# Attention bias rows: two thirds split into a rounded part and a rest, and the prompt pairs' convolution steps cut in pieces

### What does this kernel compute?

```python
s_loc = jnp.einsum('bnqhd,brnkhd->bhnqrk', q_row, k_blk).astype(jnp.float32) * ATTN_SCALE + bias[None]
s_loc = jnp.where(col_valid[:, :, None, :], s_loc, MASK_VALUE)
s_ctx = jnp.einsum('bnqhd,bphd->bhnqp', q_row, ctx_k).astype(jnp.float32) * ATTN_SCALE
p = jax.nn.softmax(jnp.concatenate([s_loc, s_ctx], axis=-1), axis=-1)
...
mu = jnp.mean(u, axis=-1, keepdims=True)
var = jnp.mean(jnp.square(u - mu), axis=-1, keepdims=True)
u = (u - mu) * lax.rsqrt(var + LN_EPS) * ln_g + ln_b
```

### Which lines change?

GpSimd copies the identity to the format fp32r, and for the bias groups 0 and 2 it makes a rounded copy (`high`) and the rest (`low`), in parts of the tiles `yh` and `yl` that are free at that time. For the heads of these groups the bias comes into PSUM by two products of the rounded format in place of one in f32; group 1 stays as it was. The semaphore `s_cc` counts the two splits too. The centring of the convolution (four tiles) is done at one tile in each of four rounds of VectorE's loop, in place of four tiles in one; the squares are made in two instructions of two tiles, in two rounds of ScalarE's loop. The fillers ahead of the step X0 are three in place of four.

```diff
@@ -219,7 +219,7 @@
 
 
 STEP_BUSY = {(-1, "tr"): 3, (-1, "A"): 1, (-1, "Nt"): 2,
-             (0, "X0"): 4, (0, "T0"): 2, (0, "T1"): 2, (0, "T2"): 2}
+             (0, "X0"): 3, (0, "T0"): 2, (0, "T1"): 2, (0, "T2"): 2}
 SHIFT = dict(ZU=-1, QMq=-1, QMms=-1, QM=-1, S0=-1, S1=-1, O=-1, OL0=-1, OL1=-1, OS=-1, F0=-2, F1=-2, F1a=-2, F1b=-2, F2=-2, Fb=-2, k0b=0, out=0)
 SHIFT["in"] = 0
 SHIFT["bon"] = SHIFT["AV"] = 0
@@ -367,6 +367,14 @@
 
         third = HA // 3 * 6 * GRID
         Bm = [carve(ring, at, HA // 3, 6, GRID)[0] for at in (0, third, 2 * PIECE)]
+        split = {0: (yh[:, 6:10], [yh[:, 10:14]]), 2: (yl[:, 10:14], [yh[:, 14:16], yl[:, 14:16]])}
+        ident_r = asp[:, 7 * HW:7 * HW + P]
+
+        def bias_parts(h):
+            high, low = split[h // 4]
+            n = 4 // len(low)
+            return high[:, h % 4], low[h % 4 // n][:, h % n]
+
         cv, o = carve(ring, 2 * third, 768)
         assert o <= 2 * PIECE
         ckT, o = carve(ring, 2 * PIECE + third, 6, P)
@@ -781,6 +789,17 @@
             bias_rows(pool, 0, 1)
             pool.wait_ge(s_blk, P_OUT)
             pool_tt = nc.gpsimd.tensor_tensor
+
+            nc.gpsimd.tensor_copy(ident_r, ident)
+            for n_, g in enumerate((0, 2)):
+                pool.wait_ge(s_Bmask, n_ + 1)
+                high, low = split[g]
+                rows = Bm[g].rearrange("p h r c -> p h (r c)")
+                link(nc.gpsimd.tensor_copy(high, rows))
+                n = 4 // len(low)
+                for k, part in enumerate(low):
+                    last = pool_tt(part, rows[:, n * k:n * k + n], high[:, n * k:n * k + n].bitcast(F32), ALU.subtract)
+                last.then_inc(s_cc, 1)
             root(stat[:, 40:43])
             pool.wait_ge(s_root, roots[0])
             for t in range(3):
@@ -799,10 +818,10 @@
                     pool_tt(xmc[:, LEVELS * d + l, :].rearrange("p (i g n) -> p i g n", i=2, n=2 << l), *both, ALU.add)
             pool_tt(idc, ident[:, 0:CHUNK], ident[:, CHUNK:P], ALU.add)
             pool_tt(s2c[:, 0], consts[:, C_SAME2:C_SAME2 + CHUNK], consts[:, C_SAME2 + CHUNK:C_SAME2 + P], ALU.add).then_inc(s_cc, 1)
-            pool.wait_ge(s_cc, 1)
+            pool.wait_ge(s_cc, 3)
             pool_tt(s2c[:, 1], s2c[:, 0], m4c[:, 1, 0, :], ALU.mult)
             pool_tt(s2c[:, 0], s2c[:, 0], m4c[:, 0, 0, :], ALU.mult).then_inc(s_cc, 1)
-            pool.wait_ge(s_cc, 2)
+            pool.wait_ge(s_cc, 4)
             idb = idc.unsqueeze(1).broadcast_to([P, HH, CHUNK])
             pool.wait_ge(s_grow, 1)
             for g in range(2):
@@ -1028,7 +1047,7 @@
             def cached(b):
                 if b == 0:
                     pe.wait_ge(s_cache, 32)
-                    pe.wait_ge(s_ccen, 1)
+                    pe.wait_ge(s_ccen, BT)
                 else:
                     pe.wait_ge(s_ckc, b)
                 for i in range(3):
@@ -1042,7 +1061,7 @@
                 last.then_inc(s_knt, 1)
 
             def conv_var():
-                pe.wait_ge(s_csq, 1)
+                pe.wait_ge(s_csq, 2)
                 pe.wait_ge(s_ckc, 2)
                 for t in range(BT):
                     last = mm(ps[0:1, 5, 0:CW], consts[:, C_MEAN:C_MEAN + 1], csq[:, t, :], start=(t == 0), stop=(t == BT - 1))
@@ -1066,7 +1085,10 @@
                 if m >= 2:
                     pe.wait_ge(s_ex, 2 * m - 2)
                 if t == 1 and i % 2 == 0:
-                    pe.wait_ge(s_Bmask, (1, 3, 3)[i // 2])
+                    if i == 2:
+                        pe.wait_ge(s_Bmask, 3)
+                    else:
+                        pe.wait_ge(s_cc, 1 + i // 4)
                 if t == 1 and i == 0:
                     pe.wait_ge(s_ckc, 2)
                 banks = (0, 1) if m % 2 == 0 else (6, 7)
@@ -1076,7 +1098,13 @@
                         mm(ps[:, b, 0:P], qkT[r, i, toks(t)], qkT[r, 6 + i, 0:P], start=True, stop=True).then_inc(s_sc, 1)
                 else:
                     for k, b in enumerate(banks):
-                        mm(ps[:, b, 0:2 * P], ident, Bm[i // 2][:, 2 * (i % 2) + k, 4 - 2 * t:8 - 2 * t, :].rearrange("p r c -> p (r c)"), start=True, stop=False)
+                        near = slice((4 - 2 * t) * GRID, (8 - 2 * t) * GRID)
+                        if i // 2 == 1:
+                            mm(ps[:, b, 0:2 * P], ident, Bm[1].rearrange("p h r c -> p h (r c)")[:, 2 * (i % 2) + k, near], start=True, stop=False)
+                        else:
+                            high, low = bias_parts(2 * i + k)
+                            mm(ps[:, b, 0:2 * P], ident_r, high[:, near], start=True, stop=False)
+                            mm(ps[:, b, 0:2 * P], ident_r, low[:, near], start=False, stop=False)
                     for r, b in zip(rows, banks):
                         mm(ps[:, b, 0:2 * P], qkT[r, i, toks(t)], qkT[r, 6 + i, P:TOK], start=False, stop=True)
                     for r, b in zip(rows, banks):
@@ -1353,7 +1381,7 @@
                     turn(2 * m - 2)
                     turn(2 * m - 1)
                 if m == NP - 1:
-                    pe.wait_ge(s_cc, 2)
+                    pe.wait_ge(s_cc, 4)
                     pe.wait_ge(s_ex, 2 * m)
                     rwkv_step(-1, "lora", 0)
                 if m == NP:
@@ -1703,10 +1731,9 @@
                 if m == NP:
                     rwkv_step(-1, "exps", 0)
                     rwkv_step(-1, "eT", 0)
-                if m == 3:
-                    ac.wait_ge(s_ccen, 1)
-                    AC(csq, cbuf, ACT.Square).then_inc(s_csq, 1)
                 if m in (3, 4):
+                    ac.wait_ge(s_ccen, BT)
+                    AC(csq[:, 2 * m - 6:2 * m - 4, :], cbuf[:, 2 * m - 6:2 * m - 4, :], ACT.Square).then_inc(s_csq, 1)
                     cached(m - 3)
 
             ac.wait_ge(s_G, 32)
@@ -2041,11 +2068,10 @@
             link(V.tensor_scalar(scol, modcol[:, 4 * KT:5 * KT, :], 1.0, None, ALU.add))
             link(V.tensor_tensor(scol, scol, n2, ALU.mult))
             link(V.tensor_copy(modcol[:, 5 * KT:6 * KT, :], vcol[:, 0, 32 + 5 * KT:32 + 6 * KT].unsqueeze(2).broadcast_to([P, KT, 2])))
-            def conv_center():
-                dv.wait_ge(s_cmean, 1)
-                for t in range(BT):
-                    last = V.tensor_tensor(cbuf[:, t, :], cbuf[:, t, :], ps[:, 5, 0:CW], ALU.subtract)
-                last.then_inc(s_ccen, 1)
+            def conv_center(t):
+                if t == 0:
+                    dv.wait_ge(s_cmean, 1)
+                V.tensor_tensor(cbuf[:, t, :], cbuf[:, t, :], ps[:, 5, 0:CW], ALU.subtract).then_inc(s_ccen, 1)
 
             def conv_row():
                 dv.wait_ge(s_cvar, 1)
@@ -2255,12 +2281,12 @@
                 if u >= 5 and u % 2 == 1:
                     result((u - 5) // 2)
                 if u == len(ATT) + 1:
-                    dv.wait_ge(s_cc, 2)
+                    dv.wait_ge(s_cc, 4)
                     dv.wait_ge(s_G, 32)
                     dv.wait_ge(s_out, 32)
                     rwkv_step(-1, "b", 0)
-                if u == 4:
-                    conv_center()
+                if 2 <= u < 2 + BT:
+                    conv_center(u - 2)
                 if u == 12:
                     conv_row()
                 if u == 14:
```

### What did one profiled run look like?

One profiled execution on the slowest core, in us unless ns is written; L12 is line 12 of the kernel. 1 busy time (PEld: TensorE's weight loads), 2 busy tenths in 40 slices (PEclk: granted clock), 3 DMA queues, 4 the chain that ended last, 5 costly groups with the idle time before them and its releaser, 6 DMA issues.

```text
span 2108.6 us, 41423 instructions
## 1 busy us (share of the span) xinstructions
PE 2042.1 (97%) x17750; PEld 1800.5 (85%) x17750; DVE 1204.3 (57%) x2074; ACT 737.1 (35%) x1298; POOL 231.6 (11%) x385
## 2 busy tenths in 40 slices
PE   5999999999999999999999999999999999999997
PEld 3579999876677877788999999999999998887886
DVE  2337757866768786545555455555546544445544
ACT  3232222223555544224423233332332333333333
POOL 1000000002255453100000000000000000000001
PEclk9999999999999999999999999999999999999999
DMA  9998868665010100743444444444444446343341
GB/s 359 356 347 297 289 226 291 220 229 178 1 39 4 31 12 26 280 138 137 149 167 150 137 165 154 142 153 160 145 143 168 135 139 240 121 138 122 122 138 60
DMA packets 204648, 342.85 MB, mean 163 GB/s; under 512 B 14462, under 2 KB 138164, under 8 KB 202353
## 3 DMA queue, kind: packets, MB, share of 16 engines
q1 hardware_dynamic: 192960, 301.20, 41.5%
q0 software_dynamic: 11504, 39.00, 5.0%
HBM read 332.62 MB, written 10.31 MB: 163 GB/s over the span
## 4 chain that ended last, share of the span: by engine, by line
PE 89%; DVE 4%; DMA 2%; ACT 2%; issue 1%; POOL 1%; SPq 0%; DVEq 0%; ACTq 0%; POOLq 0%
PE ps L906 25%; PE ps L907 25%; PE ps L908 25%; PE ps L949 2%; DMA ring<-in_w_mod_dram 2%; PE ps L1140 1%; PE ps L1148 1%; PE ps L1131 1%; PE ps L1265 1%; PE ps L1158 0%; PE ps L1207 0%; PE ps L919 0%; PE ps L1079 0%; POOL w_mix L752 0%; PE ps L1093 0%
## 5 line engine op out<-in xcount | busy, mean ns | idle before, releaser
L1872 DVE TENSOR_TENSOR w_split<-ring,w_split 128x1024 fp32r<-128x1024 f32 (+1 forms) x392 | 476.6, 1218 | 538.8 <-ACT w_split L1517 537.6
L1517 ACT ACTIVATE w_split<-ring 128x1024 fp32r<-128x1024 f32 (+1 forms) x392 | 411.4, 1052 | 840.3 <-PE ps L908 763.9
L906 PE MATMUL ps<-h_split,w_split 128*128 128x384 f32 x1776 | 595.9, 336 | 0.7 <-DVE h_split L2331 0.7
L908 PE MATMUL ps<-h_split,w_split 128*128 128x384 f32 x1776 | 593.4, 334 | 0.0
L907 PE MATMUL ps<-h_split,w_split 128*128 128x384 f32 x1776 | 593.4, 334 | 0.0
L906 PEld LDWEIGHTS ps<-h_split,w_split 128*128 128x128 f32 x1776 | 333.4, 188 | 8.3 <-issue 7.8
L907 PEld LDWEIGHTS ps<-h_split,w_split 128*128 128x128 f32 x1776 | 333.4, 188 | 0.0
L908 PEld LDWEIGHTS ps<-h_split,w_split 128*128 128x128 f32 x1776 | 333.4, 188 | 0.0
L906 PE MATMUL ps<-w_split,h_split 128*128 128x512 f32 (+1 forms) x528 | 200.2, 379 | 0.3 <-DVE w_split L1872 0.2
L907 PE MATMUL ps<-w_split,h_split 128*128 128x512 f32 (+1 forms) x528 | 196.1, 371 | 0.0
L908 PE MATMUL ps<-w_split,h_split 128*128 128x512 f32 (+1 forms) x528 | 196.0, 371 | 0.0
(11 more groups left out here) (424 smaller groups left out, 2559.4 us busy)
## 6 DMA issues: line engine op xcount, KB each, us to landing
ring<-in_w_up_dram SPq DMA_DIRECT2D x88, 1024.0 KB, 4.8
ring<-in_w_in_dram SPq DMA_DIRECT2D x46, 1024.0 KB, 7.5
ring<-in_w_down_dram SPq DMA_DIRECT2D x44, 1024.0 KB, 5.5
ring<-in_w_mod_dram SPq DMA_DIRECT2D x64, 512.0 KB, 7.4
ring<-in_w_mod_dram SPq DMA_DIRECT2D x32, 1024.0 KB, 5.9
arena<-in_w_mod_dram POOLq DMA_DIRECT2D x32, 512.0 KB, 5.5
ring<-in_w_out_dram SPq DMA_DIRECT2D x16, 1024.0 KB, 5.8
consts<-in_w_mod_dram POOLq DMA_DIRECT2D x64, 256.0 KB, 4.5
```

The source lines that it names most:

```text
L906: mm(o_, lh, rh, start=start, stop=False)
L908: return mm(o_, ll, rh, start=False, stop=stop)
L1517: AC(wh[k % SPLITS][:, 0:width(n)], arrived(n), ACT.Copy).then_inc(s_hi, 1)
L1872: V.tensor_tensor(wl[k % SPLITS][:, 0:w], arrived(n), wh[k % SPLITS][:, 0:w].bitcast(F32), ALU.subtract).then_inc(s_lo, 1)
```

### How fast was the old version?

| what | value |
|---|---|
| time, median of 3 runs | 2112.06 us (2111.35 to 2114.25) |
| profiled execution: its own time | 2110.43 us |
| profiled execution: span | 2108.6 us |
| granted TensorE clock, mean | 0.995 |
| TensorE busy in the span | 2042.1 us (97%) |
| VectorE, ScalarE, GpSimd busy | 57%, 35%, 11% |
| prompt pairs, 510.55 to 528.50 us: TensorE, VectorE, ScalarE, GpSimd busy | 15.49, 12.26, 12.12, 0.00 us |
| latent pairs, 528.50 to 577.47 us: TensorE, VectorE, ScalarE, GpSimd busy | 44.78, 35.17, 28.28, 10.98 us |

### What was expected?

The prediction took the attention stage's chain of waits through the latent pairs' bias products as the bound: 2.3 + 0.27 + 0.3 = about 2.9 us off 2112.06, so 2109.2 us, between 2106.3 and 2111.5.

### Faster or slower?

Run time stayed within half a per cent, up by 0.19%.

The changed kernel takes 2116.07 us (median of 20 runs, 2113.04 to 2120.32), the kernel before 2111.44 us (20 runs beside them, 2107.91 to 2116.60). The ratio is 1.0019 with a 95% interval of 1.0013 to 1.0025: slower by 4.0 us (0.0019 x 2111.44), between 2.7 and 5.3 us, where a gain of 2.9 us was forecast. The two medians by themselves lie 4.6 us apart.

A forecast was written before the change was run, and what follows sets the result against it.

The forecast's parts named there:

- GpSimd is idle then: Attention stage: GpSimd splits two groups from 511 us, done near 524 us, ahead of the first latent pair at 528.5 us.
- VectorE has the same work: Prompt pairs: four centring steps, 1.91 us in one block, are spread; with the halved squares this wins some 0.3 us.
- The way to the other side: GpSimd's SBUF access slows VectorE, the split lands after 528.5 us, first latent pair waits 5 us: 2114.5 us; slower 0.09.
- The bias products: Latent pairs: two products cost 0.24 us instead of 0.86 us; six changed pairs on the chain save 2.3 us.
- The dropped filler: Filler step: one product dropped, a fourth of 1.09 us, saving 0.27 us.
- The rest of the kernel only starts earlier: After the attention stage: the remaining kernel only starts earlier, with no term of its own in the sum.

### Why was the prediction wrong?

The forecast was a gain of 2.9 us, with slower by over 0.2% at 9%; the kernel became slower by 4.0 us (2.7 to 5.3).

**The main cause.** GpSimd splits the bias rows in five instructions of 1.5 to 3.5 us each, at the time when the softmax of the prompt pairs starts. VectorE's copies and tensor-scalar operations that meet one of them end only when it ends: a copy of 32 elements took 3.30 us in place of 0.18, and the softmax scalings 1.58 and 0.98 us in place of 0.29. Together they lost 6.2 us of VectorE's time, ahead of TensorE, which stood idle and then ran at half its clock from 520 to 532 us. With the split left out (the new products then add leftover numbers in place of the bias), the changed kernel took 0.9982 of the time of before; with the split added to the kernel before and nothing else changed, 1.0018; with the same split made in 48 short instructions, 0.9988. No other part of the change has that effect: the convolution pieces alone gave 0.9996. That the split is the cause is shown; that it costs 3.8 us by itself and 7.8 us on top of the rest of the change (1.0019 against 0.9982) is explained only as far as the intervals reach, some 3 us.

**"GpSimd is idle then", so the split is free.** This step failed. Whether GpSimd has time was asked, and whether the split is done in time: it was done at 519.8 us, ahead of the estimated 524 us and long ahead of the first use at 533.7 us. What it does meanwhile to VectorE was put into the sum at nothing, and measured 6.2 us of VectorE's time. The busy share of an engine doesn't show that it holds something another one needs.

**"VectorE has the same work", so the prompt pairs win 0.3 us.** The work was the same, its duration was not: VectorE was busy for 17.39 us of the prompt stage in place of 11.59, and the stage grew from 16.7 to 23.1 us (another trace of the kernel before has 19.4 us). The 0.3 us forecast for the pieces themselves are too little to be measured: alone they gave 0.9996 (0.9987 to 1.0005).

**The way to the other side was named, and priced for the wrong wait.** The prediction named GpSimd's and VectorE's contention for SBUF and gave 2114.5 us for it, but by the split landing late. It landed early. What it cost was VectorE's own waiting, and then the clock; that 2114.5 us lies near the measured 2116.07 us is luck. The chance of 9% was too small, and the trace of before could have told so. It shows two such waits beside GpSimd, the second beside a subtraction of the very size that the split uses (timelines of the kernel before):

```profile
538.03 1.41 POOL L794 TENSOR_TENSOR w_mix<-consts 128x256 f32<-128x256 f32 x2
...
538.86 0.80 DVE L2093 TENSOR_SCALAR w_mix<-w_mix,stat 128x384 f32<-128x384 f32 x1
...
625.47 3.44 POOL L870 TENSOR_TENSOR h_split<-h_f,h_split 128x1536 fp32r<-128x1536 f32 x1
...
627.84 1.35 DVE L2224 SCALAR_TENSOR_TENSOR u_buf<-w_mix,u_buf 128x256 f32<-128x256 f32 x1
```

The softmax scaling of this shape takes 0.42 us elsewhere and took 0.80 us here; it ended at 539.66 us, after the second of GpSimd's two instructions (to 539.44). VectorE's operation on two SBUF tiles takes 0.43 us elsewhere and took 1.35 us; it ended at 629.19 us, after GpSimd's subtraction (to 628.91). So that VectorE can be held to the end of a GpSimd instruction could be read before the change was made.

**The bias products: right.** Products of the rounded format with 256 columns were read at 0.12 us each and came at 0.12 us; the latent pairs fell from 49.0 to 46.6 us, 2.4 us, where 2.3 us were counted along the chain. In the three other traces with these products they take 47.1 to 47.4 us, and in the three others without them 49.0 to 49.6 us. The dropped filler brought 0.23 us (1.09 to 0.86 us), forecast 0.27.

**"The rest of the kernel only starts earlier": not borne out.** The part after the attention took 1535.3 us in place of 1531.2 us. In the changed kernel TensorE stands idle for 1.03 us at 845 us and then runs at 0.50 of its clock, and 3.7 us are lost there. The three other traced kernels with the new products and one filler less have this gap too; the four traces without them have not. The sum put this at nothing, and where the gap comes from stays open. It is not what tips the balance: the changed kernel without the split has the gap as well and is 3.8 us faster than the kernel before.

**The clock was not in the sum at all.** The kernel before already fell to half the clock in this stage, after 1.9 us of centring in one block. How long the fall lasts differs between executions of one kernel: the variance products, which end the stage, took 2.78 and 4.50 us in two traces of the kernel before and 4.47 us in the changed kernel. But with fourteen filler products in the idle places of the changed kernel, and GpSimd's split unchanged, the median time came back to 0.9994 of before, and its executions took 2109.0 to 2111.0 us where their mean granted clock was 0.994 or more, and 2114.1 to 2116.7 us where it was 0.992 or less. The Trainium skill, "TensorE: Matmul & The Clock Gate", section "What's actually happening", says that the clock follows how busy the engine has been recently and has the two levels seen here. How the loss divides between waiting and clock stays open. In the one pair of traces 3.6 of the stage's 6.4 us were lost by the end of VectorE's waits and the rest after them; but the filler kernel's profiled execution was one of its slowest, its stage 21.8 us long, and the unchanged kernel's own stage took 16.7 us in one trace and 19.4 us in another, with the same work and another course of the clock.

### What carries over to other kernels?

Work moved to an idle GpSimd isn't free for VectorE: look for VectorE's copies and tensor-scalar operations on SBUF tiles, and its operations on two SBUF tiles, that will run beside it. If there are any, cut GpSimd's work into short instructions, or move it to where VectorE only reduces from PSUM (this second way was not tried here). The same split in pieces of 128 columns took nearly twice GpSimd's time and turned a loss of 4.0 us into a gain of 2.5 us. Then look at what TensorE does during a new wait, since the time after it may run at half the clock, as from 520 to 532 us here. And before trusting an idle engine, look in the trace of before for instructions that took longer than others of their shape: a wait of the kind that made this change slow stood there, with 0.80 us in place of 0.42.

### What did the runs show of the hardware that was not expected?

An instruction of VectorE of 0.18 us was held for the rest of a GpSimd instruction of 3.47 us, and ended 0.04 us after it; a reduction from PSUM beside the same GpSimd work kept its length. The same program has stages that differ by 2.7 us (16.7 and 19.4 us) and a tail that differs by 3.3 us (1531.2 and 1534.5 us) between two executions, and the clock falls at other places in them; a single pair of traces would have charged 7.0 us to a change that costs 4.0 us.
